# A hybrid decoder layer: in the projection stage the rows are scaled on GpSimd, their statistics taken a pair ahead, the root split among the key chains, and the block choice moved

**Trace summary.** The page is one execution under the profiler, slowest core; times in us unless marked ns, Lnnn a source line. Parts: engine busy times, 40 slices in busy tenths (PEclk is TensorE's granted clock), DMA queues, the critical chain, the costliest instruction groups (busy, mean ns, idle before and its releaser), DMA issues. The chain is left out here.

```text
span 3175.8 us, 76075 instructions; the slowest of 8 cores (3158.9 to 3175.9 us)
## 1 busy us (share of the span) xinstructions
PE 2770.5 (87%) x26151; PEld 1804.3 (57%) x26151; DVE 1642.2 (52%) x3846; ACT 2298.5 (72%) x3398; POOL 674.8 (21%) x830
## 2 busy tenths in 40 slices
PE   6777777787828999999899999599999999999998
PEld 3344443443416666666666666366666666666665
DVE  2777676777723242312111113267667666766665
ACT  2887888888738999989999999455555555555554
POOL 0424343333400010111111001022222222222222
PEclk9888888889958999999999999799999999999999
DMA  9322221211153333344320213201211111111100
GB/s 283 107 83 75 78 89 60 85 62 57 44 94 98 90 86 78 108 119 130 87 58 11 46 36 104 81 25 40 71 38 38 38 38 38 48 64 38 38 15 28
DMA packets 156226, 222.59 MB, mean 70 GB/s; under 512 B 11344, under 2 KB 120528, under 8 KB 154512
## 3 DMA queue, kind: packets, MB, share of 16 engines
q1 hardware_dynamic: 149056, 208.33, 22.9%
q0 software_dynamic: 4352, 8.46, 0.9%
q10 hardware_dynamic: 2448, 0.94, 0.1%
HBM read 165.14 MB, written 52.58 MB: 69 GB/s over the span
## 5 line engine op out<-in xcount | busy, mean ns | idle before, releaser
L1228 ACT ACTIVATE PP<-SB 128x1024 bf16<-128x1024 f32 (+1 forms) x1104 | 1008.9, 1101 | 62.0 <-PE SB L1169 46.9
L1575 ACT ACTIVATE ACC<-PU,FCB,FCW 128x256 f32<-128x256 f32 x704 | 395.5, 564 | 519.1 <-PE PU L1484 517.5
L1484 PE MATMUL PU<-HT,WUP 128*128 128x258 bf16 x5632 | 718.3, 274 | 13.6 <-DVE ACC L1657 6.8
L1484 PEld LDWEIGHTS PU<-HT,WUP 128*128 128x128 bf16 x5632 | 537.4, 98 | 209.9 <-issue 60.9
L1169 PE MATMUL SB<-HEAD 96*128 96x256 bf16 x4096 | 642.8, 277 | 8.2 <-issue 8.2
L1652 DVE SCALAR_TENSOR_TENSOR ACC<-PU,FCW,ACC 128x256 f32<-128x256 f32 x704 | 339.5, 483 | 353.6 <-ACT ACC L1575 353.1
L1202 PE MATMUL OB<-HEAD,PP 128*128 128x65 bf16 x8576 | 451.4, 195 | 43.9 <-issue 11.9
L1202 PEld LDWEIGHTS OB<-HEAD,PP 128*128 128x128 bf16 x8576 | 361.5, 98 | 202.0 <-issue 186.8
L1729 POOL TENSOR_TENSOR ACTT<-ACC 128x256 bf16<-128x256 f32 x352 | 256.3, 728 | 855.8 <-ACT ACC L1579 853.4
L1255 DVE RECIPROCAL RD<-OB 128x2 f32<-128x2 f32 x128 | 21.8, 170 | 662.5 <-PE OB L1202 662.2
L1169 PEld LDWEIGHTS SB<-HEAD 96*128 96x128 bf16 x4096 | 330.4, 98 | 39.3 <-issue 6.5
(11 more groups left out here) (200 smaller groups left out, 3114.9 us busy)
## 6 DMA issues: line engine op xcount, KB each, us to landing
X<-xs SPq DMA_DIRECT2D x16, 2048.0 KB, 10.9
STG<-w_up SPq DMA_DIRECT2D x22, 1024.0 KB, 5.5
STG<-w_ada SPq DMA_DIRECT2D x16, 1024.0 KB, 7.3
XD<-xs SPq DMA_DIRECT2D x16, 1024.0 KB, 5.7
out<-XD SPq DMA_DIRECT2D x16, 1024.0 KB, 5.0
STG<-w_down SPq DMA_DIRECT2D x11, 1024.0 KB, 5.2
GT<-w_in SPq DMA_DIRECT2D x8, 1024.0 KB, 16.2
KT_s<-KT SPq DMA_DIRECT2D x16, 512.0 KB, 2.9
```

The lines of the kernel that those rows point to most:

```text
L1228: e.activation(out=PP[n % 4][:, 0:w], in_=SB[n % 3][:, 0:w], func=AF.Exp, scale=0.125).then_inc(p_ok, 1)
L1484: ins = e.matmul(PU[n % 3][:, 0:258], lhsT=WUP[:, kc, lo:lo + 128], rhs=HT3[q % 2][:, kc, :], start=kc == 0, stop=kc == 7)
L1575: e.activation(out=ACC[k % 3][:, half, :], in_=PU[n % 3][:, 0:256], func=AF.Identity, scale=FCW[:, mm, 0:1], bias=FCB[:, mm:mm + 1]).then_ ...
```

**Starting point.**

- time, median of 3 runs: 3181.88 us (3181.74 to 3183.71)
- profiled execution: 3178.16 us, span 3175.9 us
- busy, whole span: PE 87%, ACT 72%, DVE 52%, POOL 21%
- 520 to 900 us, inside phase 1: PE 273.85 us, DVE 273.65 us, ACT 300.04 us, POOL 133.77 us of 380; granted clock 0.88
- one pair: the first activation of the root starts at 527.50, 578.34, 629.54 and 681.00 us

**Reference program.**

```python
def reference(x, c, ...):
    h = rmsnorm(x, norm1_g[l]) * (1.0 + sc1) + sh1
    z = h @ w_in[l]                       # 1024 -> q | k | v | xr | gr, 512 columns each
    q = rmsnorm(q.reshape(B, S, ATTN_HEADS, HEAD_DIM), q_norm_g[l])
    k = rmsnorm(k.reshape(B, S, ATTN_HEADS, HEAD_DIM), k_norm_g[l])
    attn = moba_attention(q, k, v)        # top-3 blocks by q . mean(k of block), and the own block
    xr = causal_dwconv(xr, lru_conv_w[l], lru_conv_b[l])
    lru = rg_lru(xr, ...) * jax.nn.gelu(gr)
    mix = jnp.concatenate([rmsnorm(lru, lru_out_g[l]), rmsnorm(attn, attn_out_g[l])], axis=-1)
    x = x + g1 * (mix @ w_out[l])
...
def rg_lru(xb, w_a, b_a, w_x, b_x, lam):
    r = jax.nn.sigmoid(xb @ w_a + b_a)    # per head
    i = jax.nn.sigmoid(xb @ w_x + b_x)    # per head
    log_a = -LRU_C * r * jax.nn.softplus(-lam)
    a = jnp.exp(log_a)
    u = jnp.sqrt(-jnp.expm1(2.0 * log_a)) * (i * xb)
    h[t] = a[t] * h[t-1] + u[t]           # associative scan
```

**Patch.**

- ScalarE's `norm` goes; GpSimd gets a `norm(p)` that scales the four row tiles of a pair, called for pair p + 1 between `keep_halo(p)` and `means(p)`.
- `stats` for pair p + 2, in place of p + 1, stands among the V evacuations and the gates; `rstd(p + 1)` stands in the next pair behind the first key chain.
- `root` is split: its logarithm behind the first key square, its exponential behind the first key chain.
- On VectorE `choose(p - 1)` goes from the end of its own pair to the next pair, between the two halves of the input gate; the scans start one key later; `choice_evac` and TensorE's `choice_tr` follow later.
- `ysquare` stands one evacuation later on ScalarE, `rsum` one X bank later on TensorE.

```diff
--- before.py
+++ after.py
@@ -403,8 +403,6 @@
                         feat("K", p, 0, 512, k_mm, True)
                         feat("K", p, 1, 512, k_mm)
                         ksum(p, 0)
-                        if p >= 1:
-                            choice_tr(p - 1, 256)
                         cast_by(p, 2)
                         feat("K", p, 2, 512, k_mm)
                         ksum(p, 1)
@@ -412,6 +410,8 @@
                         ksum(p, 2)
                         cast_by(p, 3)
                         feat_own("Q", p, 0, 0, q_mm)
+                        if p >= 1:
+                            choice_tr(p - 1, 256)
                         ksum(p, 3)
                         cast_by(p, 4)
                         feat_own("Q", p, 1, 0, q_mm)
@@ -422,9 +422,9 @@
                         feat("X", p, 1, 1536, x_mm)
                         cast_by(p, 6)
                         feat("X", p, 2, 1536, x_mm)
+                        feat("X", p, 3, 1536, x_mm)
                         if p >= 1:
                             rsum(p - 1, 256)
-                        feat("X", p, 3, 1536, x_mm)
                         if p + 1 < NP:
                             hn_round(p + 1, 0)
                         cast_by(p, 8)
@@ -497,13 +497,6 @@
                         a.need(a.put(e.activation(out=ST[p % 2][:, 4:8], in_=ST[p % 2][:, 0:4], func=AF.Ln, scale=1.0 / D, bias=EPS)))
                         e.activation(out=ST[p % 2][:, 8:12], in_=ST[p % 2][:, 4:8], func=AF.Exp, scale=-0.5).then_inc(st_ok, 1)
 
-                    def norm(p, t):
-                        if t == 0:
-                            e.wait_ge(st_ok, p + 1)
-                            if p >= 1:
-                                e.wait_ge(tr_ok, 4 * p)
-                        e.activation(out=HN[:, t, :], in_=X[p % 2][:, t, :], func=AF.Copy, scale=ST[p % 2][:, 8 + t:9 + t]).then_inc(hn_ok, 1)
-
                     def ksquare(p, c):
                         e.wait_ge(k_mm, 4 * p + c + 1)
                         if c >= 2:
@@ -570,9 +563,12 @@
                             e.wait_ge(sc_ok, 4 * p)
                         e.activation(out=I[:, c, :], in_=bank("I", p, c)[:], func=AF.Tanh, scale=0.5, bias=HBX[:, c:c + 1]).then_inc(i_ev, 1)
 
-                    def root(p):
+                    def root_ln(p):
                         e.wait_ge(a2_ok, 4 * p + 4)
-                        a.need(a.put(e.activation(out=R[:], in_=R[:], func=AF.Ln, scale=-0.25, bias=0.25)))
+                        a.put(e.activation(out=R[:], in_=R[:], func=AF.Ln, scale=-0.25, bias=0.25))
+
+                    def root_exp(p):
+                        a.need(a.n)
                         e.activation(out=R[:], in_=R[:], func=AF.Exp, scale=0.5).then_inc(om_ok, 1)
 
                     def ysquare(p, n):
@@ -602,8 +598,6 @@
                     for t in range(4):
                         stats(0, t)
                     rstd(0)
-                    for t in range(4):
-                        norm(0, t)
                     e.wait_ge(const_in, 16 * len(consts))
                     a.need(a.put(e.activation(out=LAM[:], in_=LAM[:], func=AF.Exp, scale=-1.0)))
                     e.activation(out=LAM[:], in_=LAM[:], func=AF.Ln, bias=1.0).then_inc(lam_ok, 1)
@@ -636,65 +630,56 @@
                             stats(1, 3)
                             rstd(1)
                             xevac(0, 2)
-                            norm(1, 0)
-                            norm(1, 1)
                             xevac(0, 3)
-                            norm(1, 2)
-                            norm(1, 3)
                         else:
-                            root(p - 1)
-                            if nxt:
-                                stats(p + 1, 0)
                             ksquare(p, 0)
-                            if nxt:
-                                stats(p + 1, 1)
+                            root_ln(p - 1)
                             ksquare(p, 1)
                             kln(p, 0)
+                            kexp(p, 0)
+                            root_exp(p - 1)
                             if nxt:
-                                stats(p + 1, 2)
-                            kexp(p, 0)
+                                rstd(p + 1)
                             ksquare(p, 2)
                             kln(p, 1)
-                            if nxt:
-                                stats(p + 1, 3)
                             kexp(p, 1)
                             ksquare(p, 3)
                             kln(p, 2)
-                            if nxt:
-                                rstd(p + 1)
                             kexp(p, 2)
                             qsquare(p, 0)
                             kln(p, 3)
-                            if nxt:
-                                norm(p + 1, 0)
                             kexp(p, 3)
                             qsquare(p, 1)
                             qln(p, 0)
-                            if nxt:
-                                norm(p + 1, 1)
                             qexp(p, 0)
                             xevac(p, 0)
                             qln(p, 1)
-                            ysquare(p - 1, 256)
                             qexp(p, 1)
                             xevac(p, 1)
-                            if nxt:
-                                norm(p + 1, 2)
+                            ysquare(p - 1, 256)
                             xevac(p, 2)
-                            if nxt:
-                                norm(p + 1, 3)
+                            xevac(p, 3)
+                        more = p + 2 < NP
+                        if more:
+                            stats(p + 2, 0)
+                        if p >= 1:
                             yrstd(p - 1, 256)
-                            xevac(p, 3)
                         vevac(p, 0)
+                        if more:
+                            stats(p + 2, 1)
                         vevac(p, 1)
                         rtanh(p, 0)
                         rtanh(p, 1)
                         vevac(p, 2)
+                        if more:
+                            stats(p + 2, 2)
                         aexp(p, 0)
                         aexp(p, 1)
                         rtanh(p, 2)
                         vevac(p, 3)
                         rtanh(p, 3)
+                        if more:
+                            stats(p + 2, 3)
                         aexp(p, 2)
                         aexp(p, 3)
                         gsquare(p, 0)
@@ -706,7 +691,8 @@
                         itanh(p, 3)
                         gtanh(p, 1)
 
-                    root(NP - 1)
+                    root_ln(NP - 1)
+                    root_exp(NP - 1)
                     e.wait_ge(q_mm, 2 * NP + 1)
                     e.wait_ge(qs_mm, 2 * NP)
                     e.activation(out=KSQ[0][:, 0:4 * NH], in_=RING[0][:, 0:4 * NH], func=AF.Square).then_inc(qsq_ok, 1)
@@ -794,6 +780,8 @@
                         e.wait_ge(i_ev, 4 * p + 4)
                         e.wait_ge(xc_ok, 4 * p + 4)
                         e.scalar_tensor_tensor(out=I[:], in0=I[:], scalar=1.0, in1=XC[:], op0=ALU.add, op1=ALU.mult).then_inc(ix_ok, 1)
+
+                    def gate_root(p):
                         e.wait_ge(om_ok, p + 1)
                         e.wait_ge(ix_ok, p + 1)
                         e.tensor_tensor(out=I[:], in0=I[:], in1=R[:], op=ALU.mult).then_inc(u_ok, 1)
@@ -886,18 +874,29 @@
                         nxt = p + 1 < NP
                         if p >= 1:
                             input_gate(p - 1)
-                        for c in range(4):
-                            knorm(p, c)
-                            if p == 0 and c >= 2:
-                                cast(c + 2)
-                            if c == 1 and p >= 1:
-                                choice_evac(p - 1, 256)
-                            if p >= 1:
-                                scan(p - 1, c)
-                        qnorm(p, 0)
-                        if p >= 1:
+                            choose(p - 1, 256)
+                            knorm(p, 0)
+                            gate_root(p - 1)
+                            knorm(p, 1)
+                            scan(p - 1, 0)
+                            knorm(p, 2)
+                            scan(p - 1, 1)
+                            choice_evac(p - 1, 256)
+                            knorm(p, 3)
+                            scan(p - 1, 2)
+                            qnorm(p, 0)
+                            scan(p - 1, 3)
+                            qnorm(p, 1)
                             mixed(p - 1)
-                        qnorm(p, 1)
+                        else:
+                            knorm(0, 0)
+                            knorm(0, 1)
+                            knorm(0, 2)
+                            cast(4)
+                            knorm(0, 3)
```

(14 more changed lines are left out.)

**Predicted.** No engine was full in phase 1; waits passing between engines set a pair of about 51 us. Saving 4 us a pair, 60 us in all, gave 3122 us, 8 times in 10 between 3080 and 3165 us.

**After the run.** New time over old: 1.0187, so slower.

The changed kernel is slower: 1.0187 times the time before, 95% interval 1.0102 to 1.0272. Its profiled execution took 3229.25 us, against 3178.16 us before. Three of its four compared executions took 3229 to 3234 us; the fourth, 3275.88 us, makes the interval wide.

A forecast was written before the change was run, and what follows sets the result against it.

The forecast's parts named there:

- GpSimd's four scalings: Row scaling on GpSimd, before the block means: 1.4 to 2.3 us each, 6 to 9 us a pair, in idle time.
- The upper 9 us of the estimate: Upper end of the 6 to 9 us a pair forecast for GpSimd's scalings, at 2.3 us each.
- The 4 us a pair: Phase 1 loop: net saving counted for the whole change, 60 us in all.
- three waits of TensorE: Phase 1, nearly every pair: waits for gate evacuation, first key square and scaled rows, 131 us summed; change acts on all.
- that for the scaled rows: TensorE's wait in phase 1 for rows scaled by ScalarE, 34.9 us in all, which the change was to act on.
- That for the gate evacuation: TensorE's wait in phase 1 for the gate evacuation behind the block choice, 53.0 us; choice moved from in front.
- that at the first key: TensorE's wait in phase 1 for the first key square behind the root, 42.9 us; square put ahead of root.
- The other term of its sum: TensorE matmuls slower after waits: three slow stretches of up to 2.4 us in some 14 pairs, up to 100 us.
- The other side: Slower case: GpSimd scalings much over 2.3 us or slowing scans; 2 us a pair, about 3210 us; chance 0.07.
- Its second half: Part of the slower case: GpSimd's scalings slow VectorE's scans, so means, bf16 copies and gates come late; no separate size.

**Why the prediction was wrong.**

The prediction said 3122 us, faster: 4 us less in each of some 15 pairs. The kernel came out 1.0187 times as slow (profiled 3229.25 us against 3178.16 us), with a pair at 52.62 us where it had been 50.85 us.

**The main cause.** The row scaling moved to GpSimd takes 14 us in each pair there and stands in its queue ahead of the block means, and the bf16 copies for the gates stand behind those. Between the statistics, which the scalings need, and the last K, which the means need, GpSimd has 6.8 us; so the means start 7.1 us late, run beside the first half of VectorE's convolution and lengthen it, and the copies come late: TensorE waited 77.6 us for them, against 4.3 us before. With the scaling alone put back on ScalarE a pair took 49.02 us and not 52.62 us, and the kernel 0.992 of the time before. With ScalarE scaling and the means delayed by a wait alone, no work added, a pair took 53.33 us: lateness suffices. With the sums of the block means left out and GpSimd scaling, a pair took 46.48 us, 2.4 us less than with ScalarE scaling: without them behind, the scalings cost the loop nothing.

**The step that failed** was the size and the place of one term. GpSimd's four scalings were to take 1.4 to 2.3 us each, 6 to 9 us a pair, in its idle time before the block means. They took 3.5 us each, 2.83 us at the least, 14 us a pair. The size was borrowed from casts and from a product of two tensors; a product with one scalar for each partition had been in no row. And GpSimd's wait of up to 21.9 us for K was taken as room, although the scalings could not start before the statistics: in the changed kernel GpSimd idled 12.0 us until these came and had 6.8 us left until K. The upper 9 us of the estimate would not have fitted into that either.

**The start was left out.** In the first pair there is no lead: the statistics of the next rows come at 94.6 us, GpSimd's scalings end at 109.0 us, and TensorE stood 18.1 us for them, against 10.2 us with ScalarE scaling. With scaling on ScalarE the first root, which marks a pair, started at 123.8 us, in the changed kernel at 143.7 us: 20 of the 74 us by which the last root moved (859.1 to 933.0); the loop's 15 x 3.6 us are the rest. Some 11 of the 20 us stay when the means are left out of both kernels (124.9 against 136.0 us), so the other 9 go with the means in the queue.

**What was right, and in part by luck.** The 4 us a pair were there to be had: the reordering alone, with the scaling on ScalarE, brought a pair from 50.85 to 49.02 us, and with the means left out as well, moving the scaling brought it from 48.86 to 46.48 us, together 4.2 us. But the prediction counted on three waits of TensorE, and only that for the scaled rows went. That for the gate evacuation was 53.0 us before and 55.7 us after, and that at the first key only changed its releaser (42.9 and 39.3 us). The other term of its sum, matmuls that run slower after a wait, moved more. In the kernel before, sixteen matmuls right after a wait had taken 6.05 us at a granted clock of 0.59 of full speed, and sixteen in a steady stretch 3.61 us at 1.00. The reordering alone left TensorE's time out of work where it was (11.7 and 11.4 us a pair) while its busy time fell by 1.4 us and the granted clock rose from 0.88 to 0.91; in the kernel with a pair of 46.48 us the clock was 0.95, and of the 4.3 us a pair by which it beat the kernel before (means of eleven pairs) 2.8 us were busy time and 1.5 us waits. So the size came near the 4 us counted though two of its three waits stayed. All of it, and more, was given back in GpSimd's queue.

**The other side** named in the prediction, scalings over 2.3 us each that make means, copies and gates late in every pair, 3210 us, was the mechanism that came; with a chance of 0.07 for slower it was priced far too low. Its second half, scalings that slow the scan, was seen (1274 ns without them, 1437 ns with them, the means left out of both) but did not set the time: of those two kernels the one with the slower scan was the faster. It is not free: with GpSimd's scaling written as a product of two tensors the scan took 1981 ns, and TensorE waited 78.6 us for what follows from it and not 46.7 us.

**What stays open** is how the changed kernel's loss divides between the queued copies and the lengthened convolution. Each can nearly do it alone. With the means delayed by a wait, the convolution ended no later (18.2 us after the last K against 18.8 us without the wait, in one pair of each), so only the copies were late, and a pair took 53.33 us. With the copies taken out of GpSimd's queue and given to VectorE in the changed kernel, a pair still took 52.03 us; TensorE waited 97.2 us for them, since they follow a convolution whose instructions took 1246 ns and not 1001 ns, but VectorE then had about 2 us of work more.

**What to carry to other kernels.**

Before work is moved to an idle engine, find the stretch between its input's arrival and the next instruction in that engine's order, after the change, and hold the cost of exactly that form of instruction against it; idle time before the input is ready is no room. Ask next what stands behind it in the queue and whom that feeds: here 14 us in a gap of 6.8 us delayed work that had done no harm where it stood, and cost 3.6 us a pair. Price the first iterations, where no lead exists, by themselves.

**What the runs showed of the hardware.**

The same scaling of 128x1024 f32 to bf16 on GpSimd took 2832 ns at least as a product with a scalar of each partition, and 1888 ns at least as a product with a spread tensor, though the second reads one operand more; ScalarE took 1132 to 1164 ns. The Trainium skill, GPSIMD Engine Reference, section 3.1, gives 1.8 cycles at 1.2 GHz an element as the best case of a loop on GpSimd, from which an estimate for 1024 elements would be 1.5 us. Neither form reached it here: their shortest instances took 1.8 and 1.2 times as long.

VectorE and GpSimd hold each other up, and only in some instructions. The timeline in the changed kernel of the first of the four scalings, which run from 523.74 to 537.74 us, and of VectorE beside them:

```profile
523.27 2.29 DVE L787 TENSOR_TENSOR GT<-GT 128x2048 f32<-128x2048 f32 x1 [0.97 <-ACT GT L572]
523.74 4.55 POOL L974 TENSOR_SCALAR HN<-X,ST 128x1024 bf16<-128x1024 f32 x1 [12.02 <-ACT ST L498]
...
528.25 1.27 DVE L797 TENSOR_TENSOR_SCAN GT<-GT,HS 128x512 f32<-128x512 f32 x1
...
529.76 0.74 DVE L748 SCALAR_TENSOR_TENSOR KT<-RING,GK,SQR 128x512 bf16<-128x512 f32 x1
...
532.25 2.01 DVE L797 TENSOR_TENSOR_SCAN GT<-GT,HS 128x512 f32<-128x512 f32 x1
...
535.01 2.08 DVE L804 SCALAR_TENSOR_TENSOR EX<-EX,GT 128x1024 f32<-128x1024 f32 x1
```

Where both inputs lie in SBUF (scan, LRU product, convolution) one instruction stretches from 1.27 to 2.01 us or from 1.21 to 2.08 us, or else the scaling does: the one that began 0.47 us behind a VectorE product of 2.29 us took 4.55 us and not 2.84 us. Where one input comes from PSUM, TensorE's output banks (K and Q normalisation), the instruction keeps its 0.72 to 0.75 us. The Trainium skill, SBUF — State Buffer, section "Who interferes with whom", says that a VectorE instruction with two SBUF inputs contends with a GpSimd instruction that reads SBUF and one with at most one SBUF input does not; the trace agrees with both. The convolution's instructions ran from 732 to 2840 ns in the changed kernel with a median of 946 ns, and from 734 to 2844 ns with a median of 740 ns before.
